# Two layers of attention, retention and grouped experts on one core: second-half modulation blocks of layer 1 moved, router folded, retention entered tile by tile

### What does this kernel compute?

```python
for layer in range(2):
    mod_x = silu(c) @ ada_w[layer] + ada_b[layer]        # ada_w[layer]: 1024 x 6144, six blocks of 1024
    mod_c = silu(c_ctx) @ ada_w[layer] + ada_b[layer]
    sh1, sc1, g1, sh2, sc2, g2 = split(mod_x, 6)          # blocks 0 to 5; the same for the context
    hx = rmsnorm(x, norm1_g) * (1 + sc1) + sh1
    y = even_mixer(...) if layer == 0 else odd_mixer(...) # neighbourhood attention / retention, 4 heads
    x = x + g1 * y
    h2 = rmsnorm(x, norm2_g) * (1 + sc2) + sh2
    x = x + g2 * hier_moe(h2)                             # the context likewise in layer 0
def hier_moe(h):
    gp = softmax(h @ gw + gb)                             # 4 groups, the best one
    el = h @ ew + eb                                      # 32 experts, the best 2 of 8 in the group
    # each expert: (silu(h @ w1) * (h @ w3)) @ w2, hidden 256; all weights of a layer: 96 MB
```

### What does the change do?

- The blocks 1,2 and 1,3 are computed behind layer 0's logits and behind its table of slots, 1,4 behind the experts of layer 0, 1,5 behind layer 1's logits. Their loads move behind the output projection's, behind the experts' stream of layer 0, and behind the output projection of layer 1.
- The router works on the unnormed residual: its weights are multiplied by the scale (`scale_router`), the shift's contribution is computed once (`shift_logits`, `add_bias`), and the reciprocal root multiplies the logits afterwards. In layer 0 the four tiles are handled in three parts, two weight chunks at a time; in layer 1 the logits come without the turn back. The last tile's `modulated` moves behind the choice of the experts. The stores of `h2` stand ahead of the fourth and eighth unit of the stream instead of the eighth and twelfth.
- Between the experts of layer 0 and retention the tiles 0 and 1 are combined, normed and turned one at a time. The gate and value weights of head 0 are loaded ahead of the results' loads, the q and k weights behind them. The low part of head 0's value weights is made by VectorE (`low_weights(14, 15, 16, 17)`) instead of GpSimd (`low_values(0)`).

```diff
-AFTER_PAIR = {0: (("modT", 1, 0), ("modT", 1, 1)), 2: (("ada", 1, 2),), 5: (("ada", 1, 3),), 8: (("ada", 1, 4),),
-              11: (("ada", 1, 5),)}
+AFTER_PAIR = {0: (("modT", 1, 0), ("modT", 1, 1))}
+
+
+TURNED_AFTER = {"q": (0, 3), "k": (0, 4)}
...
+    add("shift", 0)
     for i in range(8):
         add("wo", 0, i // 2, i % 2)
+        if i == 1:
+            add("bias", 0)
+    for t in range(4):
+        for half in range(2):
+            add("rT", 0, t, half)
+    for part in range(3):
+        add("logitsT", part)
+    add("logits", 0)
 
     def experts(layer):
...
-U_ADA = (0, 4, 16, 24, 32, 40, 48, 52, 56, 60, 64, 68)
-U_WOUT_E = 72
-U_MOE0 = 76
-U_WIN_O = U_MOE0 + 3 * EXPERTS
+U_WOUT_E = 56
+U_MOE0 = 68
+U_WIN_O = U_MOE0 + 3 * EXPERTS + 4
 U_WOUT_O = U_WIN_O + 48
-U_MOE1 = U_WOUT_O + 16
+U_MOE1 = U_WOUT_O + 20
+U_ADA = (0, 4, 16, 24, 32, 40, 48, 52, 60, 64, U_WIN_O - 4, U_MOE1 - 4)
+
+
...
+FIRST_HEAD = (4, 5, 0, 1, 2, 3)
+LATER_HEADS = (0, 1, 4, 5, 2, 3)
...
-            for a in range(6, 12):
+            for a in range(6, 8):
                 ada_block(a)
             for m in range(4):
                 rows(w_out_e, U_WOUT_E + m, 256 * m)
+            for a in range(8, 10):
+                ada_block(a)
 
             def moe_stream(layer, u0):
 
                 for g in range(GROUPS):
                     for m in range(3 * PER_GROUP):
                         n = u0 + 3 * PER_GROUP * g + m
-                        if g == 0 and m in (8, 12):
-
-                            for t in (range(2), range(2, 4))[m == 12] if layer == 0 else range(2) if m == 12 else ():
+                        if g == 0 and m in (4, 8):
+
+                            for t in (range(2), range(2, 4))[m == 8] if layer == 0 else range(2) if m == 8 else ():
                                 sp.wait_ge(s_h2, 4 * layer + t + 1)
...
+            ada_block(10)
             for h in range(R_HEADS):
                 j = 12 + 6 * h
-                columns(w_in_o, split_unit(j), R_QK * h)
-                columns(w_in_o, split_unit(j + 1), D + R_QK * h)
-                if h == 0:
-                    load_results(0)
+                if h:
+                    columns(w_in_o, split_unit(j), R_QK * h)
+                    columns(w_in_o, split_unit(j + 1), D + R_QK * h)
                 for m in range(2):
                     columns(w_in_o, split_unit(j + 2 + m), 2 * D + R_HEADS * R_V + R_V * h + 256 * m)
                 for m in range(2):
                     columns(w_in_o, split_unit(j + 4 + m), 2 * D + R_V * h + 256 * m)
+                if h == 0:
+                    load_results(0)
+                    columns(w_in_o, split_unit(j), R_QK * h)
+                    columns(w_in_o, split_unit(j + 1), D + R_QK * h)
             for m in range(8):
                 rows(w_out_o, split_unit(OUT_J + m), 256 * m)
+            ada_block(11)
             moe_stream(1, U_MOE1)
             overflow(1)
             load_results(1)
 
...
-                done(pool, job("rT", layer, nt - 1, 1))
...
-            low_values(0)
...
+                if layer == 0:
+                    squares(0, 1)
+                    roots(0, 2)
+                    squares(2)
+                    roots(2, 3)
+                    rows_out(0, (0, 1))
+                    squares(3)
+                    for t in range(1, 4):
+                        rows_out(t)
+                    roots(3, 4)
+                else:
+                    squares(0)
+                    roots(0, 1)
+                    rows_out(0, (0, 1))
+                    squares(1)
+                    rows_out(1)
+                    roots(1, 2)
                 for k in range(2):
...
+            high_weights(14, 15, 16, 17)
+            act.activation(warm[:, :], const("ones")[:, 0:1], ACT.Sqrt)
+            weigh_first(0, 0)
+            weigh_first(0, 1)
+            mean_squares([0], None, combined(0))
+            roots(0, 1)
+            weigh_first(0, 2)
+            mean_squares([1], None, combined(0))
+            roots(1, 2)
+            turn_rows(1, [0])
+            weigh_first(0, 3)
+            turn_rows(1, [1])
             high_weights(12, 13)
-            for t in range(3):
-                weigh_first(0, t)
-            mean_squares(range(2), None, combined(0))
-            roots(0, 2)
-            weigh_first(0, 3)
-            turn_rows(1, range(2))
-            high_weights(14, 15, 16, 17)
             mean_squares(range(2, 4), None, combined(0))
             roots(2, 4)
 
-            def silu_gate(h):
...
+            def shift_logits(layer):
+
+                n = job("shift", layer)
+                begin(pe, n)
+                taken(pe, job("modT", layer, 3))
+                pe.wait_ge(s_rw, 64 * (layer + 1))
+                for s in range(2 if layer == 0 else 1):
+                    ins = product(n, bank(n)[0:1, 36 * s:36 * s + 36],
+                                  [(mod2T[:, layer, 0, k, s:s + 1], rw[:, k, :]) for k in range(KC)], mark=False)
+                ins.then_inc(full_s[n % BANKS], 1)
+
+            def shift_to_rows(layer):
+
+                n = job("bias", layer)
+                begin(pe, n)
+                taken(pe, job("shift", layer))
+                product(n, bank(n)[:, 0:72 if layer == 0 else 36], [(const("ones")[0:1, :], shift_row(layer))])
+
+            def turn_mixed(layer, t):
+
+                pe.wait_ge(s_mixed, 4 * layer + t + 1)
+                for half in range(2):
+                    n = job("rT", layer, t, half)
+                    begin(pe, n)
+                    for k in range(4):
+                        at = (4 * half + k) * P
+                        turn(n, bank(n)[:, k * P:(k + 1) * P], res[:, t, at:at + P], P, k == 3)
+
+            def logits(layer, tiles):
+
+                n = job("logits", layer)
+                begin(pe, n)
+                pe.wait_ge(s_scaled, layer + 1)
+                for t in tiles:
+                    for half in range(2):
+                        taken(pe, job("rT", layer, t, half))
+                    product(n, bank(n)[:, 64 * t:64 * t + 36],
+                            [(hT[:, k, t * P:(t + 1) * P], scaled_router(layer, t // 2)[:, k, :]) for k in range(KC)],
+                            mark=t == TILES[layer] - 1)
+
+            shift_logits(0)
             for i in range(8):
                 project_out(i)
+                if i == 1:
+                    shift_to_rows(0)
+            for t in range(4):
+                turn_mixed(0, t)
+
+            pe.wait_ge(s_scaled, 1)
+            for part, tiles in enumerate((range(2), [2], [3])):
+                n = job("logitsT", part)
+                begin(pe, n)
+                for t in tiles:
+                    for half in range(2):
+                        taken(pe, job("rT", 0, t, half))
+                cols = slice(tiles[0] * P, (tiles[-1] + 1) * P)
+                for k in range(0, KC, 2):
+                    for i in range(2):
+                        ins = pe.matmul(bank(n)[64 * i:64 * i + 64, cols], scaled_router(0, tiles[0] // 2)[:, k + i, :],
+                                        hT[:, k + i, cols], start=k == 0, stop=k == KC - 2)
+                ins.then_inc(full_s[n % BANKS], 1)
+            n = job("logits", 0)
+            begin(pe, n)
+            for part in range(3):
+                taken(pe, job("logitsT", part))
+            for t in range(4):
+                product(n, bank(n)[:, 64 * t:64 * t + 36], [(half_logits[:, t * P:(t + 1) * P], both_halves)],
+                        mark=t == 3)
 
             def route(layer):
                 S = SLOTS[layer]
                 nt = TILES[layer]
...
+                ada(1, (2, 5)[layer])
...
+                if layer == 0:
+                    ada(1, 3)
...
+            ada(1, 4)
+            mod_turn(1, 3)
+            mod_turn(1, 4)
...
-            turn_rows(1, range(2))
-            high_weights(14, 15, 16, 17)
...
+            turn_rows(1, [0])
+            weigh_first(0, 3)
+            turn_rows(1, [1])
             high_weights(12, 13)
-            for t in range(3):
-                weigh_first(0, t)
-            mean_squares(range(2), None, combined(0))
-            roots(0, 2)
-            weigh_first(0, 3)
-            turn_rows(1, range(2))
-            high_weights(14, 15, 16, 17)
             mean_squares(range(2, 4), None, combined(0))
...
+            shift_logits(1)
             pe.wait_ge(s_ry_low, 2)
             weights_ready(OUT_J + 7)
             for i in range(4):
                 for m in (6, 7):
                     output_part(i, m, last=m == 7)
+            shift_to_rows(1)
+            for t in range(2):
+                turn_mixed(1, t)
+            logits(1, range(2))
             route(1)
...
+            def scale_router(layer):
+
+                dve.wait_ge(s_rw, 64 * (layer + 1))
+                if layer == 0:
+                    tt(both_halves, const("ident")[:, 0:36], const("ident")[:, 64:100], ALU.add)
```

(127 more changed lines are left out.)

146 lines of the change are left out of this document (76 added, 70 removed).

### What did one profiled run look like?

How to read it: one execution, slowest core, us unless ns; L and a number is a source line. 1 busy time by engine, 2 the same in 40 slices (tenths; PEclk the granted TensorE clock), 3 DMA queues, 4 the chain that set the end, 5 groups by cost and what they waited for, 6 DMA issues and landing times.

```text
span 1239.9 us, 14606 instructions
## 1 busy us (share of the span) xinstructions
PE 960.6 (77%) x6112; PEld 619.4 (50%) x6112; DVE 376.7 (30%) x668; ACT 289.9 (23%) x446; POOL 147.8 (12%) x164
## 2 busy tenths in 40 slices
PE   4799998889859887777358999999986656655640
PEld 2577775444447443434147887878775422212210
DVE  2642135542541010100386624242625210100003
ACT  4411224421111010100262443434511010100002
POOL 2301013100030202010113020202100100000000
PEclk9799999999979999999868999999998686767776
DMA  9937778990539999999760614242575599999973
GB/s 343 314 118 277 275 277 305 406 390 18 186 119 418 418 421 419 421 420 421 265 223 26 204 53 151 70 134 97 178 285 227 193 424 419 421 421 421 420 293 126
DMA packets 89596, 341.39 MB, mean 275 GB/s; under 512 B 10876, under 2 KB 35960, under 8 KB 63288
## 3 DMA queue, kind: packets, MB, share of 16 engines
q1 hardware_dynamic: 78024, 314.86, 64.8%
q0 software_dynamic: 11504, 25.56, 6.3%
HBM read 336.02 MB, written 16.94 MB: 285 GB/s over the span
## 4 chain that ended last, share of the span: by engine, by line
PE 54%; DMA 33%; DVE 7%; SPq 2%; ACT 2%; issue 2%; POOLq 0%; POOL 0%; DVEq 0%; ACTq 0%
PE bank L1187 39%; DMA ring<-in_moe_w_dram 30%; PE bank L1490 4%; PE bank L1516 3%; PE bank L1216 3%; PE bank L1193 3%; DMA ring<-in_ada_w_dram 1%; DMA arena<-y_d 1%; SPq L540 1%; PE bank L1350 1%; DVE stat L1712 1%; DMA arena<-h_d,gidx 1%; SPq L594 1%; ACT arena L900 1%; DMA y_d<-arena,sidx 0%
## 5 line engine op out<-in xcount | busy, mean ns | idle before, releaser
L1490 PE MATMUL bank<-ring,arena 128*64 128x256 f32 (+1 forms) x2048 | 212.2, 445 | 78.7 <-DMA ring<-in_moe_w_dram 76.6
L1490 PEld LDWEIGHTS bank<-ring,arena 128*64 128x64 f32 (+1 forms) x2048 | 109.9, 136 | 180.8 <-DMA ring<-in_moe_w_dram 126.0
L1516 PE MATMUL bank<-ring,arena 128*64 128x512 f32 (+1 forms) x512 | 103.6, 724 | 56.9 <-DMA ring<-in_moe_w_dram 56.9
L1187 PE MATMUL bank<-ring_parts,hT_parts 128*128 128x512 f32 x352 | 128.5, 395 | 3.1 <-DVE arena_parts L2163 3.1
L1187 PE MATMUL bank<-hT_parts,ring_parts 128*128 128x512 f32 (+1 forms) x288 | 107.3, 373 | 0.0
L1781 DVE TENSOR_TENSOR ring_parts<-ring,ring_parts 128x2048 fp32r<-128x2048 f32 x36 | 81.1, 2289 | 51.5 <-ACT ring_parts L923 51.5
L1187 PE MATMUL bank<-bc_gate_parts,ring_parts 128*128 128x512 f32 (+1 forms) x288 | 90.7, 383 | 7.7 <-DVE hT_parts L1772 5.2
L923 ACT ACTIVATE ring_parts<-ring 128x2048 fp32r<-128x2048 f32 x44 | 81.9, 1904 | 57.0 <-DMA ring<-in_w_in_e_dram 45.4
L1187 PE MATMUL bank<-ring_parts,arena_parts 128*128 128x512 f32 x288 | 94.5, 392 | 0.0
L2063 DVE TENSOR_TENSOR arena<-bank,arena 128x512 f32<-128x512 f32 x12 | 8.3, 692 | 281.4 <-PE bank L1490 281.4
L1516 PEld LDWEIGHTS bank<-ring,arena 128*64 128x64 f32 (+1 forms) x512 | 31.7, 143 | 123.0 <-issue 122.6
(11 more groups left out here) (203 smaller groups left out, 1046.8 us busy)
## 6 DMA issues: line engine op xcount, KB each, us to landing
ring<-in_moe_w_dram SPq DMA_DIRECT2D x192, 1024.0 KB, 26.7
ring<-in_ada_w_dram SPq DMA_DIRECT2D x48, 1024.0 KB, 15.9
ring<-in_w_in_o_dram SPq DMA_DIRECT2D x24, 1024.0 KB, 7.9
ring<-in_w_in_e_dram SPq DMA_DIRECT2D x12, 1024.0 KB, 15.5
ring<-in_w_out_o_dram SPq DMA_DIRECT2D x8, 1024.0 KB, 5.6
arena<-y_d SPq DMA_DIRECT2D x6, 1024.0 KB, 8.3
ring<-in_w_out_e_dram SPq DMA_DIRECT2D x4, 1024.0 KB, 18.0
arena<-mod_rows_d POOLq DMA_DIRECT2D x4, 1024.0 KB, 8.6
```

Source lines behind the costliest of these rows:

```text
L1187: ins = pe.matmul(where, stationary, moving, start=(start and i == 0), stop=(last and i == len(pairs) - 1))
L1490: ins = pe.matmul(bank(n)[S * i:S * (i + 1), c:c + HIDDEN], A(A_XGT + p * D + k * P + S * i, S), unit(u0 + 2 * k + w)[:, HIDDEN * e:HIDDEN ...
L1516: ins = pe.matmul(bank(n)[S * i:S * (i + 1), :], A(A_HIDT + p * 256 + k * P + S * i, S), unit(u0 + 2 * KC + per * p + i)[:, D * k + 512 * ...
```

### How long did it take before?

| what | value |
|---|---|
| TensorE matmul busy | 960.6 us, 77% |
| VectorE / ScalarE / GpSimd busy | 376.7 / 289.9 / 147.8 us |
| chain that ended last | PE 54%, DMA 33%, DVE 7%, of it `DMA ring<-in_moe_w_dram` 30% |
| `DMA` tenths of 40 slices of 31 us | `9937778990539999999760614242575599999973` |
| GB/s in the full slices | 418 to 424 |
| bytes moved | 341.39 MB, mean 275 GB/s |
| one `ring` unit | 1024.0 KB |
| `ring<-in_ada_w_dram` | x48, 15.9 us from issue to landing |

### What was expected?

Bounds: TensorE in projections and retention, the weight stream in experts, short dependent steps in attention and around routers; the change acts on the last. 9 + 5 + 5 + 2 - 2 = 19 us less, 1222 us, 1206 to 1237 (8 in 10).

### Faster or slower?

The kernel now needs 0.59% more time.

The changed kernel took 1249.44 us (median of 9 runs, 1245.39 to 1254.31) against 1241.15 us before, measured beside it (1238.85 to 1247.12). The ratio is 1.0059, 95% interval 1.0043 to 1.0076: about 7 us slower. The profiled execution took 1249.82 us, and its span is 1248.1 us against 1239.9.

What follows compares the result with a forecast made beforehand.

Steps and rivals of the forecast that it cites:

- Attention without the four blocks: Layer 0 attention: four blocks leaving free 14.9 us of TensorE, softmax steps fill part, so 9 us less.
- The experts' streams keep their length and start earlier: Experts of both layers: the weight streams, bound by full DMA, stay as long but begin sooner.
- First router: Layer 0, last residual to gather: about 10 us off, less late modulation, queued store and shared DMA; net 5 us less.
- The fold: Layer 0 router, last residual to logits, 16.4 us before: working on unnormed rows takes about 10 us off.
- The gap ahead of retention: Layer 0 experts to retention: VectorE's 8.78 us stall goes, tiles enter singly, results land some 10 us later; net 2 us less.
- Second router: Layer 1 router: 7 us less from unnormed rows, 2 lost to late modulation and block 1,5; net 5 us less.
- The fold over two tiles: Layer 1 router: the same work on unnormed rows, for two tiles, gives 7 us.
- The shift products and turns: TensorE: shift products and extra turns add 2 us.
- a way to the other side: Attention stays held by softmax steps, queue delays cost 15 us, folds return only 10: 1246 us; slower in all 0.08.

### Why was the prediction wrong?

The prediction was 19 us less, 1222 us. The kernel took 1249.44 us against 1241.15, ratio 1.0059 (1.0043 to 1.0076). The main cause is where the 16 MB of modulation weights of blocks 1,2 to 1,5 are loaded. Before, they came beside attention, where the DMA engines moved 385 GB/s and TensorE set the pace. Now they stand in or ahead of three waits that consist of transfers. With all four blocks put back into attention, the stores of `h2` (the experts' input, which GpSimd gathers) back at their places, and the folded router, the late modulation of the last tile and the entry tile by tile kept, the kernel took 1232.87 us, 16.6 us less than changed and 8 less than before (ratio to before 0.9929, 0.9907 to 0.995). By the profiles of these two kernels the moved blocks and stores cost 13.3 us in the first router, 11.6 in the gap ahead of retention (45.5 for 33.9 us, from the start of the experts' last product to retention's first projection) and 4.7 in the second router, and gave 11.9 in attention.

Point by point:

- **Attention without the four blocks, 9 us less expected, 11.0 measured** (74.6 to 63.6 us; the same code took 61.3 us in another profile, at a granted clock of 1.00 for 0.95). This held, the term was somewhat small.
- **The experts' streams keep their length and start earlier.** The length held (242.1 and 240.8 us in layer 0). The first stream started 2.7 us earlier, not the 14 that the terms for attention and router add up to.
- **First router, 5 us less expected, 7.7 more measured** (40.1 to 47.8 us from the last residual to the experts). This is the first failed step. The fold (the router's product on unnormed rows) was to take about 10 us off and took 7.7: from the last residual to the logits 15.7 us fell to 8.0. With the blocks back in attention the router took 34.6 us, 5.6 less than before, so the 5 us are about right for the fold with the late modulation. The cost of the loads is what failed. The prediction had named the store behind four units and the gather's sharing of the DMA, and allowed, together with the late modulation, about 5 us for them. Measured, the gather waited 9.62 us for the store, and its rows took 8.3 us for 3.5. What it had not asked is which buffers the two blocks hold: eight of the ring's twelve stay theirs through the output projection. So eight expert units fewer are loaded under it (10 GB/s for 87), and they go out at the logits and at the table, into the path of store and gather. With the 8 MB loaded as copies that nobody reads, their buffers held until the logits and the table, the stores at the changed kernel's places and the blocks computed in attention, the router grew from 34.6 to 44.5 us and the kernel from 1232.87 to 1242.75. So 9.9 of the 13.3 us are transfers, held buffers and the stores' place, not divided further. The other 3.4 were not split by a run. In the changed kernel the buffers come free later than in the copy's, since each block's 64 matmuls (3.7 and 5.0 us) first read them behind logits and table, so they need not be the cost of the computation itself.
- **The gap ahead of retention, 2 us less expected, 10.2 more measured** (35.3 to 45.5 us from the start of the experts' last product to the first projection; 30.1 to 40.3 from the last scatter). This is the second failed step. The prediction set about 10 us, by which the results' load would land later, against some 12 us for the end of an 8.78 us stall of VectorE and for the tiles entering singly. The delay was there: the results' load was issued 15.0 us after the start of the last product for 7.9, and took 12.9 us instead of 9.7 to land. It was not the last wait, though. ScalarE first splits four weight units, and the fourth, in the same queue behind the moved block's four units, set it free only at 625.68; the first result was used 28.2 us after the start of the last product for 12.9. The copy alone, 4 MB that nobody reads, took the stretch from 33.9 to 44.2 us and the kernel from 1232.87 to 1244.40 us. The gain was not there: with all blocks in attention the stretch measures 33.9 us, 1.4 less than before. The single tiles did shorten the path from VectorE's first step with a result to the projection, from 21.1 us to 14.9, but the results' load was issued 12.7 us after the start of the last product for 7.9, as the last product ran at a granted clock of 0.69 (5.25 us for 3.65) and the last scatter took 5.84 us to land for 2.68. And the stall lay behind the first projection (651.41 against 638.22 us). It went, but with the tiles entering singly the squares of tiles 2 and 3, the first step of their norm, came 20.3 us after the first projection for 12.0, so most of it was lost again.
- **Second router, 5 us less expected, 3.4 more measured** (311.6 to 315.0 us from retention's unbroken run to the experts of layer 1). The third failed step. The fold over two tiles was to give 7 us. From the last residual to the logits 11.4 us fell to 8.3, so it gives 3.1, and the last tile's modulation, 2.5 us, now stands behind the choice of the experts. From the last residual to the experts the kernel before took 31.8 us, the one with the blocks in attention 30.6, the changed one 35.3. What is left of those 8.3 us is almost only the product: both tiles' 32 matmuls start behind the last tile's turn and take 6.88 us at a granted clock of 0.50. Before, two groups of 16 took 3.60 us at 0.50 and 1.91 us at 1.00, and it is the norm, the turn and the copies around them that the fold removed. Per matmul at 0.50 the two forms cost about the same, 0.21 and 0.23 us. The 4.7 us between 30.6 and 35.3 came with block 1,5 and the stores' place; no run divides them.

```profile
948.19 3.60 PE L1187 MATMUL bank<-hT,rw 128*36 128x128 f32 x16 [4.03 <-ACT hT L1021]
...
954.52 1.91 PE L1187 MATMUL bank<-hT,rw 128*36 128x128 f32 x16 [0.88 <-DVE hT L1925]
...
952.81 6.88 PE L1274 MATMUL bank<-arena,hT 128*128 128x36 f32 x32
```

The first two lines are the kernel before, the third is the changed one.

- **The shift products and turns, 2 us expected, 1.6 measured** between the start of the output projection and the last residual.

The prediction had also named a way to the other side: queue delays at the gathers and at the results' load cost 15 us, the folds return 10, attention gains nothing, 1246 us. It gave all slower outcomes together 8 chances in 100. The 1246 is near the measured 1249.44 partly by luck: attention gained 11.0 us where this way gave it nothing, and the delays came to about 30 us (13.3, 11.6 and 4.7) where it had 15.

SyncE's loads delay what is issued behind them, and a gather issued by GpSimd takes longer beside them: the four loads of results took 12.9 us from issue to landing (median) in the changed kernel and with the copy in the gap, for 9.7 with the blocks in attention, and the gathered rows needed 8.3 us beside expert units for 3.6 without. The Trainium skill, "DMA: Bandwidth & Descriptors", section "Queues, rings and completion order", has a DMA engine take the descriptors of one ring in order, and go round the queue rows for which it has work, packet by packet. Both numbers agree with that.

Putting the h2 stores ahead of the units cured only the symptom. With all four stores ahead of the fourth expert unit the gather was issued 24.5 us after the last residual instead of 30.3, the experts began 4.3 us sooner after it, and their stretch grew by 5.8 us. The kernel took 1247.35 us, 2.1 less than the changed one, but from the last residual to the end the two profiles take the same, 932.7 and 932.6 us. The bytes were still to be loaded, at a rate of 420 GB/s that the stream had reached already.

From the experts' last product to the projection the changed kernel takes 45.5 us and the one with the copy alone 44.2. The 1.3 us between them can be read off: VectorE's first step with a result follows ScalarE's by 2.63 us in the changed kernel (627.10 to 629.73) and by 1.25 with the copy (625.66 to 626.91), and the steps in between are the additions for block 1,4 and the last turn and copy of its columns. The block's 64 matmuls were done by 613.0 us, 14 us before the first result was used.

Left open are two things: how the cost at the first router divides between the held buffers, the transfers, the place of the h2 stores and the blocks' own steps, and how that at the second router divides. Loading the results ahead of the weight units in the gap was not run either.

### What carries over to other kernels?

Before work is moved into a wait, ask what the wait consists of: 4 MB put into the gap, a wait for transfers, cost the kernel 11.5 us, and 8 MB at the router 9.9, while beside attention 16 MB with their matmuls cost 11.9. A ring of buffers makes the place of a load a decision about all later loads: count which units can no longer be prefetched, and where they will go out instead. Loads that cannot be avoided belong under the longest stretch of computation, even if their own computation then costs some microseconds there, as here 12 us of attention against about 30 us of waits. Before a stall on the chain is counted as a gain, see which later step it delays, and what will end that step's wait once it is gone.

### What was not expected of the hardware?

In the kernel before, a step of VectorE over 128x2 numbers took 8.77 us, beside GpSimd's subtraction of two weight units; the same step took 0.17 us elsewhere. From the timeline ahead of retention:

```profile
651.04 9.11 POOL L711 TENSOR_TENSOR ring_parts<-ring,ring_parts 128x2048 fp32r<-128x2048 f32 x2
...
651.41 8.77 DVE L1712 TENSOR_SCALAR stat<-stat 128x2 f32<-128x2 f32 x1 [1.28 <-ACT arena L900]
```

The Trainium skill, "SBUF — State Buffer", section "SBUF: two separate sides", has the two engines share a pair of ports as an exclusive lock, held for a whole instruction by the one that starts first, for VectorE's instructions in a two-port mode or with two inputs in SBUF; the other fully blocks. The two rows agree with a block: VectorE's step ends at 660.18 us and GpSimd's work at 660.15. GpSimd's 9.11 us are two instructions, and the step stood through both, not only through the first. With VectorE making the same subtraction, 2.29 us for a unit, the step over 128x2 numbers takes 0.17 us again (666.11 us in the changed kernel). Yet with all blocks in attention the stretch from the last scatter to retention's unbroken run shrank by 3.4 us only (57.9 to 54.5), and by 1.8 from the experts' last product (63.1 to 61.3): a long stall on the chain is not a gain of its length.
